# Longer rows for the dense weights and for the weight copies, and 65 copies instead of 61

### What does this kernel compute?

```
h = rms_norm(x, norm1_g)
z = h @ w_in                       # u, v, q, k, va, f and the two gates
y_sgu = chunked_sgu(gelu(u), gelu(v), ...) @ w_proj_sgu
y_fox = forgetting_attention(q, k, va, f, ...) @ w_proj_fox
x = x + (g_sgu * y_sgu + g_fox * y_fox) @ w_out
h2 = rms_norm(x, norm2_g)
# router: the best of 4 groups, the best 2 of its 8 experts
for each expert e of 32, on its tokens:
    y = (silu(xi @ w_g[e]) * (xi @ w_u[e])) @ w_d[e]     # 2048 -> 512 -> 2048
x = x + y, weighted by the gates
```

### What was edited?

Dense units after unit 0 come in two transfers of 4096 elements a row, not in four of 2048. A copy is still four transfers of 256 KB, but each is laid out as 16 rows of 8192 elements, not 32 rows of 4096. Unit 5 of experts 24, 26, 28 and 30 is copied too. One more copy hangs at unit 10, one at unit 21, one at unit 22 and one beside the router.

```diff
-CONV = [(ex, j) for ex in range(2, 32) for j in ((1, 3, 5) if ex == 31 else (1, 3))]
+CONV = [(ex, j) for ex in range(2, 32) for j in ((1, 3, 5) if ex == 31 or (ex >= 24 and ex % 2 == 0) else (1, 3))]
...
-            return slot16[u % 3], s_w16[u % 3], 64 * (u // 3 + (1 if u % 3 else 0))
+            return slot16[u % 3], s_w16[u % 3], 32 * (u // 3 + (1 if u % 3 else 0))
...
-            22: [(s_sig, 56)],
+            22: [(s_sig, 56), (s_sig, 60)],
...
-            copies[u] = [dense[u - 3]] * (1 + u % 2 if u < 21 else 1)
-
-        router_copies = [(s_o, v) for v in (25, 26, 27, 29)]
+            copies[u] = [dense[u - 3]] * (1 + u % 2)
+
+        router_copies = [(s_o, v) for v in (25, 26, 27, 28, 30)]
...
                 for q in range(4):
-                    e.dma_start(out=wb_d[d][32 * q:32 * q + 32, :], in_=wx_d[ex, j][32 * q:32 * q + 32, :]).then_inc(s_cv, 16)
+                    e.dma_start(out=wb_d[d][32 * q:32 * q + 32, :].rearrange("(p a) n -> p (a n)", a=2), in_=wx_d[ex, j][32 * q:32 * q + 32, :].rearrange("(p a) n -> p (a n)", a=2)).then_inc(s_cv, 16)
...
-                for q in range(4):
+                for q in range(4 if u == 0 else 2):
                     if u == 0:
                         e.wait_ge(s_xs[(2, 3, 4, 0)[q]], (16, 16, 16, 32)[q])
-                    e.dma_start(out=dst[:, q * 2048:(q + 1) * 2048], in_=wd_d[u][:, q * 2048:(q + 1) * 2048]).then_inc(s_w16[u % 3] if u else s_wk[q], 16)
+                        e.dma_start(out=dst[:, q * 2048:(q + 1) * 2048], in_=wd_d[u][:, q * 2048:(q + 1) * 2048]).then_inc(s_wk[q], 16)
+                    else:
+                        e.dma_start(out=dst[:, q * 4096:(q + 1) * 4096], in_=wd_d[u][:, q * 4096:(q + 1) * 4096]).then_inc(s_w16[u % 3], 16)
...
-                        if i in (0, 2, 4, 6):
+                        if i in (0, 1, 2, 4, 6):
                             copy_unit(done)
```

### What did one profiled run look like?

One profiled execution on the slowest core, in us unless ns is written; L12 is line 12 of the kernel. 1 busy time (PEld: TensorE's weight loads), 2 busy tenths in 40 slices (PEclk: granted clock), 3 DMA queues, 4 the chain that ended last, 5 costly groups with the idle time before them and its releaser, 6 DMA issues.

```text
span 2072.8 us, 32791 instructions; the slowest of 8 cores (2061.9 to 2072.8 us)
## 1 busy us (share of the span) xinstructions
PE 1880.7 (91%) x12892; PEld 1026.0 (50%) x12892; DVE 877.4 (42%) x1345; ACT 441.2 (21%) x693; POOL 285.4 (14%) x564
## 2 busy tenths in 40 slices
PE   6999999889999999999979978889889889888886
PEld 3444444664444444444666555455455455455452
DVE  5721211220533023031555655556555555556555
ACT  6642026872120110100321011011011011011010
POOL 0122122211231111111101100111111101111110
PEclk9999999999999999999999999999999999999998
DMA  9999999999989999899999999999999999999996
GB/s 259 213 118 126 121 129 124 123 111 127 123 131 138 138 137 138 132 225 166 134 139 180 212 203 196 210 203 197 210 203 197 209 205 198 209 203 199 208 204 220
DMA packets 57351, 358.39 MB, mean 173 GB/s; under 512 B 10417, under 2 KB 10673, under 8 KB 24497
## 3 DMA queue, kind: packets, MB, share of 16 engines
q0 software_dynamic: 50576, 319.98, 93.0%
q1 hardware_dynamic: 6626, 36.31, 5.4%
HBM read 603.84 MB, written 72.35 MB: 326 GB/s over the span
## 4 chain that ended last, share of the span: by engine, by line
PE 57%; DMA 38%; issue 3%; DVE 1%; ACT 0%; DVEq 0%; POOLq 0%; SPq 0%; ACTq 0%
DMA arena<-wx 35%; PE ps L753 11%; PE ps L783 5%; PE ps L589 5%; PE ps L768 5%; PE ps L885 5%; PE ps L571 4%; PE ps L930 3%; PE ps L692 3%; PE ps L707 3%; PE ps L627 3%; PE ps L866 2%; PE ps L662 2%; PE ps L642 2%; DMA arena<-xo 1%
## 5 line engine op out<-in xcount | busy, mean ns | idle before, releaser
L1408 DVE TENSOR_TENSOR arena<-arena,ps 128x1024 f32<-128x1024 f32 x240 | 293.0, 1221 | 214.2 <-PE ps L930 213.7
L885 PE MATMUL ps<-arena 128*128 128x512 bf16 x1024 | 281.3, 402 | 107.6 <-DMA arena<-wx 105.1
L930 PE MATMUL ps<-arena 128*128 128x512 bf16 x960 | 265.6, 402 | 0.0
L866 PE MATMUL ps<-arena 128*128 128x128 bf16 x4096 | 243.0, 221 | 6.3 <-DVE arena L1390 3.3
L866 PEld LDWEIGHTS ps<-arena 128*128 128x128 bf16 x4096 | 235.0, 99 | 6.5 <-issue 6.5
L885 PEld LDWEIGHTS ps<-arena 128*128 128x128 bf16 x1024 | 100.3, 102 | 256.0 <-issue 161.0
L753 PE MATMUL ps<-arena 128*128 128x512 bf16 x1024 | 222.0, 379 | 0.0
L410 POOL DMA_DIRECT2D arena<-wx x131 | 69.7, 535 | 746.1 <-PE ps L917 380.8
L416 POOL DMA_DIRECT2D wb<-wx x244 | 119.0, 506 | 362.5 <-PE ps L783 89.9
L930 PEld LDWEIGHTS ps<-arena 128*128 128x128 bf16 x960 | 98.8, 103 | 128.1 <-issue 26.0
L753 PEld LDWEIGHTS ps<-arena 128*128 128x128 bf16 x1024 | 100.1, 98 | 120.1
(11 more groups left out here) (196 smaller groups left out, 1859.2 us busy)
## 6 DMA issues: line engine op xcount, KB each, us to landing
arena<-wx POOLq DMA_DIRECT2D x131, 1024.0 KB, 26.0
wb<-wx POOLq DMA_DIRECT2D x244, 256.0 KB, 26.8
arena<-wb POOLq DMA_DIRECT2D x61, 1024.0 KB, 26.8
arena<-wd POOLq DMA_DIRECT2D x104, 512.0 KB, 19.3
arena<-xo SPq DMA_DIRECT2D x16, 1024.0 KB, 18.8
arena<-xp SPq DMA_DIRECT2D x8, 1024.0 KB, 14.7
out<-arena SPq DMA_DIRECT2D x8, 1024.0 KB, 7.0
arena<-g2B SPq DMA_DIRECT2D x1, 1024.0 KB, 28.5
```

The source lines that it names most:

```text
L866: t = e.matmul(psG[:, cc * 128:(cc + 1) * 128], mT[:, c_, j * 128:(j + 1) * 128], Sm[:, j, :], start=(j == 0), stop=(j == 7))
L885: t = e.matmul(ps[:, bank, :], XeT[ex % 2][:, c_, :], w3[:, k, :], start=(c_ == 0), stop=(c_ == 15))
L930: t = e.matmul(ps[:, 2 * hf + nn, :], SgT[x % 8][:, j, :], Yb[x % 4][:, n * 512:(n + 1) * 512], start=(q == 0), stop=(q == 1))
L1408: e.tensor_tensor(out=x1[:, j, hf * 1024:(hf + 1) * 1024], in0=x1[:, j, hf * 1024:(hf + 1) * 1024], in1=psf(2 * hf, 2), op=ALU.add).then_i ...
```

### How fast was the old version?

| what | before |
| --- | --- |
| median of 3 runs | 2078.3 us (2074.09 to 2094.52) |
| the profiled execution | 2074.34 us, span 2072.8 us |
| TensorE (PE) busy | 1880.7 us (91% of the span) |
| VectorE, ScalarE, GpSimd busy | 877.4, 441.2, 285.4 us |
| DMA, mean while the kernel runs | 173 GB/s, 358.39 MB, 57351 packets |
| transfers wb<-wx | 244 of 256 KB, 26.8 us to landing (median) |
| transfers arena<-wd | 104 of 512 KB, 19.3 us |
| transfers arena<-wx | 131 of 1024 KB, 26.0 us |
| transfers arena<-wb | 61 of 1024 KB, 26.8 us |
| chain that ended last | PE 57%, DMA 38% (arena<-wx 35%), issue 3% |

### What was expected?

TensorE was taken to set the pace until about 1050 us, DMA to bound the expert stage; four swaps of 2.0 to 2.9 us, say 11 us with a shorter queue, took 2078.3 to 2067 us, range 2053 to 2080.

### What happened to the run time?

The kernel now needs 1.6% more time.

The changed kernel is slower: 2114.3 us against 2086.4 us (medians of six runs each; the 2078.3 us ahead of the prediction is the median of three of the six). The ratio is 1.016 with a 95% interval of 1.008 to 1.024. The profiled execution took 2101.6 us, with a span of 2100.1 us against 2072.8 us before.

The account below looks back on a forecast made before the run.

Parts of the forecast that it names:

- the four added copies: At units 10, 21, 22 and the router: run under TensorE's work, 0 us if the first experts' loads land in time.
- The gain in the expert stage: Experts 24, 26, 28 and 30 read one more unit in bf16: 2.0 to 2.9 us each, 8 to 12 us saved.
- The long rows of the dense units: Before about 1050 us: longer rows and fewer transfers may make DMA cheaper, but nobody waits for it, 0 us.
- The strongest way to the other side: Rows of 8192 elements delay dense units or first expert loads: some 25 us, giving 2092 us; over 1% slower 0.08.

### Why was the prediction wrong?

**The step that failed: the four added copies were put at 0 us.** A copy reads one expert unit in f32 from device memory and writes it back in bf16. The prediction said that the added copies run under TensorE's work and cost nothing as long as the first experts' loads land in time. But the DMA had nearly no room left in that part of the kernel: a copy takes some 9.6 us of it and gives back about 2.5 us in the expert stage. The four copies alone, at the places of the change and with everything else as before, made the kernel slower by 0.91% (0.69 to 1.12%). Moved all four into the attention stage, they made a dense unit land 40 us later, stopped TensorE once for 35.9 us, and the kernel took 1.14% more (0.68 to 1.59%). This is the main cause of the measured loss. Nor was the condition the right one: in the changed kernel TensorE waited 3.3 us for the first experts' units (from 1060 to 1200 us), as before, while VectorE stood 56.6 us for the rows of x that the output projection adds, a wait that the prediction did not name.

**The price could have been read.** From 400 to 450 us the kernel before has nothing but copies in work, and the DMA is full. The DMA view of that stretch, before the change:

```profile
DMA packets 679, 5.57 MB, mean 111 GB/s; under 512 B 332, under 2 KB 332, under 8 KB 340
...
q0 software_dynamic: 672, 5.47, 99.5%
...
wb<-wx POOLq DMA_DIRECT2D x20, 256.0 KB, 51.3
```

q0 is GpSimd's queue, and the bytes are those of the bf16 side. At 5.47 MB in 50 us a copy, which lands 1.05 MB, takes 9.6 us. The prediction used the DMA share of 1.03 between 600 and 700 us only to say that nobody waits. In a stage that TensorE bounds, a share of 1 does not mean that there is room: here the next transfers made something late. The pauses were few (share 0.68 from 560 to 580 us, 0.77 from 870 to 900 us just ahead of the x rows, 0.78 from 1067 to 1090 us); together they are worth some 18 us of full DMA, an estimate from these shares, and two of the four copies went right into the second. That may be why the four cost a little less at the places of the change than in the attention (0.91% against 1.14%), but the intervals overlap.

**The gain in the expert stage was right.** Forecast were 8 to 12 us for four units read in bf16, from 2.0 to 2.9 us each. With all four copies in the attention the expert stage took 997.4 us, against 1007.4 us with the old 61 copies on the same chip: 10.0 us less. On another chip the changed program took 986.2 us and the one with long rows and 61 copies 996.1 us: 9.9 us less. In the changed kernel's first trace it is 12.9 us. Each of these is one trace. With the four copies alone and the dense rows short it did not show: the stage took 1002.7 us, as the first experts' units came late.

**The long rows of the dense units were also put at 0 us.** For units 3 to 25 that is right as far as two runs tell: with long rows there and 61 copies the kernel took 2072.1 and 2073.0 us, as before on that chip. It is wrong for units 1 and 2, which load while SyncE's queue brings the x rows that the first stage waits for: from 54 to 64 us that queue moved 1.16 MB beside long rows and 1.84 MB beside short ones. With all dense rows long and 61 copies the V product (the values of the attention) began at 184.7 us, not near 168 us, and the kernel was slower by 0.68% (0.49 to 0.88%); with units 1 and 2 alone put back it began at 166.6 us. So the loss has two causes. They add up only roughly: 0.91% and 0.68% make 1.59%, while the changed program measured 1.29% (1.05 to 1.53%) on the chip on which both were taken. The 1.6% of the result, from other runs, has an interval of 0.8 to 2.4% and fits either.

**The strongest way to the other side was named, with part of the waits and with a reason that holds for other transfers.** It spoke of rows of 8192 elements that hold an engine longer, of late dense units and late first expert loads, and of 25 us. One dense unit did come late (4.9 us), the first expert loads did not, and 40.2 us were lost ahead of the expert stage. Rows of 8192 elements cannot be the reason, since the rows of the copies had not changed at all: with them written in 4096 elements again the instructions are the same on every engine, 16 x 8192 elements a transfer in both. Longer rows did hold another queue back, but those of dense units 1 and 2.

**What the four swaps really do.** One swap replaces a read of 2.1 MB by a read of 2.1 MB, a write of 1.05 MB and a read of 1.05 MB. Four are 8.4 MB more, and the page of the profile shows just that (676.19 to 684.59 MB, at 326 GB/s in both). For a copy 3.15 MB in 9.6 us is 328 GB/s. For the expert stage an estimate from the 14 f32 and 6 bf16 units loaded between 1200 and 1300 us is 35.7 MB in 100 us, 357 GB/s. The Trainium skill gives, in "HBM Reference", section "Specifications (TRN2)", about 358 GB/s for each core when both of a pair stream. The expert stage comes to that figure, the copies stay below it. By that figure an estimate for 8.4 MB is 23 us; the kernel with the copies in the attention took 24 us more (14 to 33 us). Whether the memory or the DMA engines are the limit stays open: no run changed the one without the other.

### What carries over to other kernels?

Before moving work to a stage where an engine is "free", price it in the resource that both stages share, and look at that resource's share in every stage. Here the DMA was full in both, so one more copy at 9.6 us to save 2.5 us later could only lose. Keep the transfers of a bulk queue short where another queue brings what the critical path waits for; elsewhere their length made no difference here. And compare the compiled transfers before crediting a new layout of a contiguous block.

### What did the runs show that was not expected?

- A copy within device memory with conversion (2.1 MB read, 1.05 MB written) takes 9.3 to 10 us of the DMA, more than the 5.6 to 5.9 us estimated for loading the same unit in f32 into SBUF.
- A debt of DMA time travels. Four added copies cost 35.9 us at the V projection of the spatial gating unit when they stood in the attention; beside units 10, 21 and 22 and the router they cost waits for dense weights (4.3 and 5.6 us on TensorE), for the x rows (29.2 us on VectorE) and for the first experts' units (15.2 us).
- The wait shows at an engine that did nothing wrong: in the changed kernel the output projection waits for VectorE, and only VectorE's own row names the x rows (56.6 us).
- Half as many and twice as long transfers for dense units 3 to 25 changed neither the rate (140 against 137 GB/s from 700 to 870 us) nor the time. The Trainium skill, "DMA: Bandwidth & Descriptors", section "Bandwidth", advises 1 MiB or more a transfer; with a full queue no run here shows a gain from 512 KB to 1 MB.
